# Down units of a decoder trunk as 64-row products that alternate between the two row halves of the TensorE array

### What is the reference?

```python
for l in range(DEPTH):                       # DEPTH = 2
    h = rmsnorm(x, ln1_w[l])
    x = x + token_mixer(h, w_in[l], ..., w_out[l])
    h = rmsnorm(x, ln2_w[l])
    if l % 2 == 0:
        x = x + swiglu(h, wd_gate[0], wd_up[0], wd_down[0])      # dense, D_FF = 2816
    else:
        x = x + moe_swiglu(h, w_router[0], we_gate[0], we_up[0], we_down[0])   # top 2 of 8
return rmsnorm(x, final_norm_w)

def swiglu(h, wg, wu, wd):
    return (jax.nn.silu(h @ wg) * (h @ wu)) @ wd
```

### What does the change do?

A new function `down_by_rows` takes over every down unit that has nothing between its products: the nine plain ones of the dense part, and the second of the four output units in each of the two mixers. The other down units stay.

It splits each 128-row product into two products of 64 rows: r = 0 takes rows 0 to 63 of activation and weight, r = 1 rows 64 to 127. The unit runs in four steps. In step s the products of r = 0 go to bank s, and those of r = 1 to bank s + 2 (modulo 4), in turn. So a step has 2 (k) x 3 x 2 (r) = 12 products with 512 columns, and a unit 48 where it had 24. Each bank gets its first row half in one step and its second two steps apart from it. A new semaphore `place_left` is counted up at the end of each row half's part of a step, and steps 2 and 3 wait for the step two before them, so that the other row half no longer writes the bank that they begin. Step 0 waits for the end of the by-rows unit before.

```diff
@@ -253,6 +253,7 @@
         tile_done = sem("tile_done")
+        place_left = sem("place_left")
         added = sem("added")
@@ -1548,6 +1549,27 @@
+            by_rows = []
+
+            def down_by_rows(n, hi, lo, a_hi, a_lo, k0, first):
+
+                for step in range(2 * TT):
+                    if step >= 2:
+                        pe.wait_ge(place_left, 7 * len(by_rows) + 2 * (step - 1))
+                    elif step == 0 and by_rows:
+                        pe.wait_ge(unit_used, used(by_rows[-1]))
+                    for k in range(2):
+                        for a, w, s, e in ((a_hi, hi, True, False), (a_hi, lo, False, False), (a_lo, hi, False, True)):
+                            for r in range(2):
+                                rows = slice(64 * r, 64 * (r + 1))
+                                t, half = divmod((step + 2 * r) % (2 * TT), 2)
+                                ins = pe.matmul(YB[:, 2 * t + half, :], a[rows, k0 + k, P * t:P * (t + 1)],
+                                                w[rows, k, HALF * half:HALF * (half + 1)],
+                                                start=(first and step < 2 and k == 0 and s), stop=False)
+                                if k == 1 and e:
+                                    ins.then_inc(unit_used if step == 3 and r else place_left, 1)
+                by_rows.append(n)
+
@@ -1567,6 +1589,9 @@
                 hi, lo = (w.rearrange("p (k c) -> p k c", k=2) for w in unit(n))
+                if between is None and late is None:
+                    down_by_rows(n, hi, lo, a_hi, a_lo, k0, first)
+                    return
```

### Where does the old version spend its time?

One profiled execution on the slowest core, in us unless ns is written; L12 is line 12 of the kernel. 1 busy time (PEld: TensorE's weight loads), 2 busy tenths in 40 slices (PEclk: granted clock), 3 DMA queues, 4 the chain that ended last, 5 costly groups with the idle time before them and its releaser, 6 DMA issues.

```text
span 1220.4 us, 16849 instructions
## 1 busy us (share of the span) xinstructions
PE 1200.2 (98%) x6825; PEld 1034.3 (85%) x6825; DVE 981.1 (80%) x921; ACT 795.7 (65%) x757; POOL 50.0 (4%) x77
## 2 busy tenths in 40 slices
PE   8999999999999999999999999999999999999997
PEld 8988999999898888888888888888888888888885
DVE  5998664445669969979879879889889979979987
ACT  5956553334566548768668668668668767767764
POOL 4000000000100000000000000000000000000000
PEclk9999999999999999999999999999999999999999
DMA  9931555565646149999999999999999999999990
GB/s 281 366 125 54 189 194 185 177 201 174 207 138 208 53 156 333 373 378 387 372 379 385 376 376 384 378 386 378 378 385 376 376 384 371 374 391 380 397 343 37
DMA packets 182509, 359.59 MB, mean 295 GB/s; under 512 B 9174, under 2 KB 68892, under 8 KB 182428
## 3 DMA queue, kind: packets, MB, share of 16 engines
q1 hardware_dynamic: 178236, 343.25, 78.6%
q0 software_dynamic: 4176, 15.21, 3.2%
q10 hardware_dynamic: 16, 0.00, 0.0%
HBM read 350.57 MB, written 7.86 MB: 294 GB/s over the span
## 4 chain that ended last, share of the span: by engine, by line
PE 90%; DVE 7%; ACT 1%; issue 1%; DMA 0%; DVEq 0%; ACTq 0%
PE YB L1955 18%; PE WBS L1934 13%; PE WBS L1936 13%; PE WBS L1935 13%; PE YB L1579 6%; PE WBS L1506 4%; PE WBS L1508 4%; PE WBS L1507 4%; DVE acc L996 2%; PE WBS L1691 2%; DVE w_lo L910 2%; PE YB L1946 2%; PE YB L1970 2%; PE YB L1560 1%; PE WBS L1540 1%
## 5 line engine op out<-in xcount | busy, mean ns | idle before, releaser
L910 DVE TENSOR_TENSOR w_lo<-raw,w_hi 128x2048 fp32r<-128x2048 f32 x324 | 727.5, 2285 | 89.5 <-ACT w_hi L565 89.3
L565 ACT ACTIVATE w_hi<-raw 128x2048 fp32r<-128x2048 f32 x324 | 598.8, 1914 | 14.0 <-DMA raw<-in_w_in 10.0
L1934 PE MATMUL WBS<-w_hi,t_hi 128*128 128x512 f32 x704 | 278.8, 396 | 0.6 <-DVE w_lo L910 0.5
L1936 PE MATMUL WBS<-w_hi,t_lo 128*128 128x512 f32 x704 | 274.6, 390 | 0.0
L1935 PE MATMUL WBS<-w_lo,t_hi 128*128 128x512 f32 x704 | 274.2, 389 | 0.0
L1934 PEld LDWEIGHTS WBS<-w_hi,t_hi 128*128 128x128 f32 x704 | 132.2, 188 | 29.7 <-issue 2.9
L1936 PEld LDWEIGHTS WBS<-w_hi,t_lo 128*128 128x128 f32 x704 | 132.1, 188 | 28.3
L1935 PEld LDWEIGHTS WBS<-w_lo,t_hi 128*128 128x128 f32 x704 | 132.4, 188 | 26.1
L1506 PE MATMUL WBS<-t_hi,w_lo 128*128 128x256 f32 x448 | 127.4, 284 | 0.0
L1507 PE MATMUL WBS<-t_hi,w_hi 128*128 128x256 f32 x448 | 126.8, 283 | 0.0
L1508 PE MATMUL WBS<-t_lo,w_hi 128*128 128x256 f32 x448 | 126.8, 283 | 0.0
(11 more groups left out here) (311 smaller groups left out, 1384.8 us busy)
## 6 DMA issues: line engine op xcount, KB each, us to landing
raw<-in_we_down SPq DMA_DIRECT2D x88, 1024.0 KB, 7.1
raw<-in_we_gate SPq DMA_DIRECT2D x80, 1024.0 KB, 6.9
raw<-in_we_up SPq DMA_DIRECT2D x80, 1024.0 KB, 7.1
raw<-in_w_in SPq DMA_DIRECT2D x20, 1024.0 KB, 7.0
raw<-in_wd_gate SPq DMA_DIRECT2D x11, 1024.0 KB, 5.4
raw<-in_wd_up SPq DMA_DIRECT2D x11, 1024.0 KB, 5.5
raw<-in_wd_down SPq DMA_DIRECT2D x11, 1024.0 KB, 4.9
raw<-in_w_out SPq DMA_DIRECT2D x8, 1024.0 KB, 8.1
```

The source lines that it names most:

```text
L565: act.activation(w_hi[:, hi_slot(n, item), :], raw[slot][:], ACT.Copy).then_inc(hi_ready, 1)
L910: dve.tensor_tensor(w_lo[slot][:], raw[slot][:], w_hi[:, hi_slot(n, item), :].bitcast(F32), ALU.subtract).then_inc(lo_ready, 1)
L1934: pe.matmul(bank, xs_hi[:, k0 + k, :], hi[:, k, :], start=start, stop=False)
L1936: ins = pe.matmul(bank, xs_lo[:, k0 + k, :], hi[:, k, :], start=False, stop=stop)
```

### How fast was the old version?

| | us |
|---|---|
| median of 3 runs | 1224.6 |
| lowest and highest | 1224.06, 1225.34 |
| the profiled execution | 1222.24 |
| its span in the trace | 1220.4 |
| PE busy in the span | 1200.2 (98%) |
| VectorE busy | 981.1 (80%) |
| ScalarE busy | 795.7 (65%) |

### Faster or slower?

Change in run time: +0.34%.

| | before | changed |
|---|---|---|
| median (lowest to highest) of 6 runs each, us | 1223.94 (1222.02 to 1225.34) | 1227.97 (1225.79 to 1228.55) |
| ratio changed / before, 95% interval | | 1.0034 (1.0022 to 1.0046) |
| profiled execution, us | 1222.24 | 1228.55 |
| its span, us | 1220.4 | 1226.7 |

The change costs 0.34%, +4.0 us by the medians. It was forecast as +4.2 us.

The account below looks back on a forecast made before the run. TensorE was taken as the bound. Eleven units at 24 x (0.228 - 0.228) + 0.38 us gave +4.2 us, so 1228.8 us against a median of 1224.6, with a range of 1225.0 to 1233.0 us (0.8 inside).

Parts of the forecast that it names:

- What bounds: Dense rounds: only TensorE sets the time, with 169.00 us of work in 169.00 us at full clock.
- Part 1: Inside the changed units: the two 64-row halves run side by side, so twice the products take the same time.
- Rival 3: In the changed units, the halves take turns for F32R: +64 us, 1289 us; chance 0.10.
- Part 2: Pace inside the unit: an F32R pair takes 228 ns, as a full product does, so no gain.
- bound (a): Pace inside the unit: a pair costs what a full product of its kind costs, 228 ns, 5.47 us for 24.
- Rival 1: Inside the unit, the gap closes and a pair takes 216 ns: +1.1 us, 1225.7 us; chance 0.22.
- Rival 2: Inside the unit, each half adds its gap, 243 ns a pair: +8.0 us, 1232.6 us; chance 0.12 including late waits.
- Part 3: At both ends of each changed unit: going from 128 rows to 64 and back costs 0.38 us a unit.
- Rival 4: At unit ends and between products, the mode change is hidden and the gap closes: -3.1 us, 1221.5 us; chance 0.06.
- The signs: Dense units, first start to the next unit's: 5.8 us for the forecast, other times from 5.2 to 11.3 for rivals.
- Part 4: Waits and queues in the changed units cost 0; uncovered, 22 waits would cost some 0.16 us each, 3.5 us.
- Sum: Whole kernel: 11 x (24 x (0.228 - 0.228) + 0.38) = +4.2 us, 1228.8 us; chance 0.50.

Follow-up runs that it names:

- full_256: The kernel before with each product of the eleven plain down units split by columns into two of 256, all on 128 rows: 1226.67 us, ratio 1.0034.
- rows_256: The changed kernel with 256 columns in each 64-row product, 96 products a unit: 1231.29 us, ratio 1.0075 to the kernel before.
- quarters: The changed kernel with 32-row products in four banks, each step waiting for the whole step before: 1242.10 us, ratio 1.0162 to the kernel before.
- one_visit: The kernel before with two of the 24 full products in each of the eleven units replaced by two 64-row pairs: 1226.95 us, ratio 1.0037.

### Why was the prediction right?

- **What bounds**: right. The dense rounds stay 100% TensorE at full clock, and VectorE (87.63 of 168 us), ScalarE (73.07) and the DMA engines (57%) are as little busy as before.
- **Part 1, side by side**: right for F32R too, by the pairs in the timeline and the pace of 0.227 us. Rival 3 (+64 us) is out.
- **Part 2, the pace of a pair**: right with bound (a). The reason given, that the gap belongs to the F32R product, is what full_256 and rows_256 show: the gap is the same at half the columns, and the same with and without pairs; it is 13 to 14 ns and not 15. Rivals 1 and 2 are out. Rival 1 lived on the thought that pairing puts a load under the other half's stream. A load lies under a running product without pairs as well: in the kernel before, the load for the product of 157.31 starts at 157.07.
- **Part 3, the visit**: 0.38 us a dense unit predicted, 0.38 measured, by the four places named. It was taken from plain float32 products of 128 and 256 columns, and held for F32R with 512. One and two visits, and two units in one visit, show that it is the whole cause. In the mixers a visit cost 0.42 to 0.47. Rival 4 is out: longer products ahead hide nothing of it. That rows of plain float32 would hold for F32R was a bet, which the prediction named as its weakest point.
- **The signs**: one was worked wrongly. From the first start of a dense down unit to the first start behind it, the prediction wanted 5.8 us for the forecast and 5.55 for rival 1; it is 5.67 (157.76 to 163.43), between the two. By the prediction's own part 3 only the first pair and the way out lie between these starts, 0.11 + 0.09, so the forecast's sign should have been 5.47 + 0.20 = 5.67 and rival 1's 5.39. The way in (+0.09) lies before the first of these starts, and the late second full product (+0.11) behind the last.
- **Part 4, waits**: the new ones cost nothing, as said; across the two waits on `place_left` the pairs follow each other in 0.23 us (160.39 to 160.62, 161.75 to 161.98). But the price that I put on an uncovered wait, 0.16 us, was wrong. quarters has three of them and they cost 0.42 to 0.46 each (0.46 is a third of what its dense round of 18.74 us has over 16.98, less the visit's 0.38); with that, 22 uncovered waits would have cost 9 us or more and not 3.5.
- **Sum**: 11 visits at 0.38 gave +4.2 us; the medians moved by 4.0, the trace's own sum is 4.3 to 4.4. That the median itself came so near, 1227.97 for 1228.8, is in part luck, since the 1.6 us of the gathers can be in any run or not.

### What carries over to other kernels?

Splitting products that already fill all rows into halves that run side by side can't gain where the pair keeps the full product's pace: compare the pace of a pair and of a full product of one kind in the trace before writing it. Each change between full and half rows costs some 0.4 us here, there and back, so work of 64 rows belongs together, and a stretch of it should be long. Before a wait is added to TensorE's stream, look whether enough products are queued behind what it waits for; uncovered, one costs more than the time in flight suggests.

### What was not expected of the hardware?

- Side by side does not need products that alternate one by one. The other half's product was started while three of the first half's were still to come in the program, with blocks of six and of twelve alike.
- Four products of 32 rows ran at the pace of one of 128 rows, 0.23 us for 512 columns, loads of their weights included.
- A wait that nothing covers costs TensorE 0.42 us or more: 0.16 of the time in flight, some 0.15 until the waiting load starts, and 0.10 for loads that are not made ahead.
- At a change between 128 and 64 rows the load of the weights is not made ahead but starts with its product, in both directions (157.76 and 163.43 in the changed kernel, 159.26 and 159.92 in one_visit).
- Whether the first gathers of the MoE part run at the lower clock level differs between executions; it is worth 1.6 us of a profiled span here.

Left open: the kernel before pays the same kind of visit at each attention level and around the convolution and the 16-row gate product of every mixer. Whether these can be put together without making VectorE wait was not tried.
